# A chunked RWKV-7 scan: wide transposes on VectorE, the last eviction on ScalarE, another order of the first chunks

### Which function is being tuned?

```python
def rwkv7_scan(r, decay, k, v, a_, b_, S0):
    def step(S, inp):
        r_t, w_t, k_t, v_t, a_t, b_t = inp
        sa = jnp.einsum('bhij,bhj->bhi', S, a_t)
        S = S * w_t[:, :, None, :] + sa[..., None] * b_t[:, :, None, :] + v_t[..., None] * k_t[:, :, None, :]
        y = jnp.einsum('bhij,bhj->bhi', S, r_t)
        return S, y
...
def rwkv7_mix(pa, shift_prev, S0, W, l):
...
    y, S = rwkv7_scan(rh, dh, kh, vh, -kk, kk * ah, S0.astype(F32))
```

### Which lines change?

ScalarE evicts all halves of all system blocks. The transposes of the lower diagonal blocks into `elim` and out of it, and those into `T11`, go over all 128 partitions in one instruction each, where two instructions went over 32 partitions each; the rows of the upper blocks in `elim` are then written again by `blocks_in_high`. For chunks 0 to 7 VectorE makes `grams(0)` behind the first transpose out and `bonus_v(0)` behind `corner_out`, and the two transposes into the left half of `Tt` come last. The pieces for chunks 8 to 15 are placed anew in chunks 0 to 7. TensorE puts `keys(0)` and `values(0)` ahead of the corners of chunk 0, and `from_values(0)` between their two parts.

```diff
--- before.py
+++ after.py
@@ -766,9 +766,8 @@
                     for o in range(4):
                         eng.wait_ge(tensor_steps, e.at(f"X{f}{o}"))
                         for h in range(2):
-                            if (f, o, h) != (0, 3, 1):
-                                eng.copy(NX[HEAD[h], f, 8 * o:8 * o + 8, :], bank[4 * h + o][HEAD[h], :].rearrange("p (n s) -> p n s", n=8)
-                                         ).then_inc(scalar_steps, e.step(f"X_ev{f}{o}{h}"))
+                            eng.copy(NX[HEAD[h], f, 8 * o:8 * o + 8, :], bank[4 * h + o][HEAD[h], :].rearrange("p (n s) -> p n s", n=8)
+                                     ).then_inc(scalar_steps, e.step(f"X_ev{f}{o}{h}"))
 
                 eng.wait_ge(tensor_steps, e.at("ctok"))
                 eng.copy(ctok, bank[0][:, 0:64].rearrange("p (m g) -> p m g", m=8)).then_inc(scalar_steps, e.step("ctok_ev"))
@@ -1214,17 +1213,23 @@
                     eng.wait_ge(vector_steps, e.mine())
                     tt(chunks(r_dn(o)), chunks(proj[:, o, :]), steps65(lw[:, o, :, 1:65]), ALU.mult).then_inc(vector_steps, e.step(f"r_down{o}"))
 
-                eng.wait_ge(tensor_steps, e.at("X03"))
-                eng.wait_ge(vector_steps, e.mine())
-                eng.tensor_copy(NX[hi, 0, 24:32, :], bank[7][hi, :].rearrange("p (n s) -> p n s", n=8)).then_inc(vector_steps, e.step("X_ev031"))
-                eng.wait_ge(vector_steps, e.mine())
                 block_rows = lambda h, w: slice(64 * h + 32 * w, 64 * h + 32 * w + 32)
 
-                def blocks_in(f, h, w):
-
-                    r = block_rows(h, w)
+                every = slice(0, 128)
+
+                def blocks_in(f, r, w, name):
+
                     eng.transpose(elim[f][r, :].rearrange("p (s t) -> p s t", s=32),
-                                  NX[r, f, :, 32 * w:32 * w + 32].rearrange("p b s -> p s b")).then_inc(vector_steps, e.step(f"N_in{f}{h}{w}"))
+                                  NX[r, f, :, 32 * w:32 * w + 32].rearrange("p b s -> p s b")).then_inc(vector_steps, e.step(name))
+
+                def blocks_in_low(f):
+
+                    blocks_in(f, every, 1, f"N_low{f}")
+
+                def blocks_in_high(f, h):
+
+                    eng.wait_ge(vector_steps, e.at(f"N_low{f}"))
+                    blocks_in(f, block_rows(h, 0), 0, f"N_high{f}{h}")
 
                 def eliminate(f, first, last):
 
@@ -1232,38 +1237,31 @@
                     for j in range(first, last):
                         left, done = 31 - j, j + 1
                         pr = prod[f][:, 0:left * done].rearrange("p (t s) -> p t s", t=left)
-                        eng.wait_ge(vector_steps, e.mine() if j > first else e.at(f"N_in{f}11") if j == 0 else e.at(f"gone{f}_{j - 1}"))
+                        eng.wait_ge(vector_steps, e.mine() if j > first else e.at(f"N_high{f}1") if j == 0 else e.at(f"gone{f}_{j - 1}"))
                         tt(pr, bcast(N[:, 32 * j + j + 1:32 * j + 32], 2, done), bcast(W[:, j, 0:done], 1, left), ALU.mult).then_inc(vector_steps, e.step())
                         eng.wait_ge(vector_steps, e.mine())
                         tt(W[:, j + 1:32, 0:done], W[:, j + 1:32, 0:done], pr, ALU.add).then_inc(vector_steps, e.step(f"gone{f}_{j}"))
 
-                def blocks_out(f, h, w):
-
-                    r = block_rows(h, w)
+                def blocks_out(f, r, w, name):
+
                     eng.transpose(Tt[r, f, :, :, 32 * w:32 * w + 32].rearrange("p k n t -> p t (k n)"),
-                                  inv[f][r, :].rearrange("p (t s) -> p t s", t=32)).then_inc(vector_steps, e.step(f"T_out{f}{h}{w}"))
-
-                def corner_out(f, h):
-
-                    r = block_rows(h, 0)
-                    eng.transpose(T11[r, f].rearrange("p b s -> p s b"),
-                                  inv[f][r, :].rearrange("p (t s) -> p s t", t=32)).then_inc(vector_steps, e.step(f"T11_out{f}{h}"))
+                                  inv[f][r, :].rearrange("p (t s) -> p t s", t=32)).then_inc(vector_steps, e.step(name))
+
+                def corner_out(f):
+
+                    eng.transpose(T11[:, f].rearrange("p b s -> p s b"),
+                                  inv[f][:, :].rearrange("p (t s) -> p s t", t=32)).then_inc(vector_steps, e.step(f"T11_out{f}"))
 
                 for o in range(4):
-                    eng.wait_ge(scalar_steps, e.at(f"X_ev0{o}{int(o < 3)}"))
+                    eng.wait_ge(scalar_steps, e.at(f"X_ev0{o}1"))
+                blocks_in_low(0)
                 for h in range(2):
-                    for w in range(2):
-                        blocks_in(0, h, w)
+                    blocks_in_high(0, h)
                 eng.wait_ge(pool_steps, e.at("unit1"))
                 eliminate(0, 0, 31)
                 eng.wait_ge(vector_steps, e.mine())
                 eng.wait_ge(pool_steps, e.at("p_end"))
-                for h in range(2):
-                    blocks_out(0, h, 1)
-                for h in range(2):
-                    corner_out(0, h)
-                for h in range(2):
-                    blocks_out(0, h, 0)
+                blocks_out(0, every, 1, "T_out01")
 
 
                 def grams(n):
@@ -1326,33 +1324,34 @@
                         eng.wait_ge(vector_steps, e.at(f"y_n{m - 5}"))
                     tt(heads_of(bv[m % 5][:, :]), heads_of(bank[3][:, :]), bcast(ctok[:, m, :], 2, HD), ALU.mult).then_inc(vector_steps, e.step(f"y_bv{m}"))
 
-                FIRST = (0, 0, 5, 9, 12, 15, 19, 22, 27, 31)
+                FIRST = (0, 0, 5, 9, 12, 15, 19, 23, 27, 31)
                 grams(0)
+                corner_out(0)
                 bonus_v(0)
+                for h in range(2):
+                    blocks_out(0, block_rows(h, 0), 0, f"T_out0{h}0")
                 for n in range(NCH):
                     if n == 0:
                         for o in range(4):
                             eng.wait_ge(scalar_steps, e.at(f"X_ev1{o}1"))
-                        blocks_in(1, 0, 0)
-                        blocks_in(1, 0, 1)
-                    elif n < 5:
+                        blocks_in_low(1)
+                    elif n == 1:
+                        blocks_in_high(1, 1)
+                    elif n < 6:
+                        eliminate(1, FIRST[2 * n - 2], FIRST[2 * n - 1])
+                    elif n == 6:
+                        corner_out(1)
+                    elif n == 7:
+                        blocks_out(1, block_rows(0, 0), 0, "T_out100")
+                    if n + 1 < NCH:
+                        grams(n + 1)
+                    if 0 < n < 5:
                         eliminate(1, FIRST[2 * n - 1], FIRST[2 * n])
                     elif n == 5:
                         eng.wait_ge(vector_steps, e.at("gone1_30"))
-                        blocks_out(1, 0, 1)
-                    elif n < 8:
-                        corner_out(1, 0) if n == 6 else blocks_out(1, 0, 0)
-                    if n + 1 < NCH:
-                        grams(n + 1)
-                    if n == 0:
-                        blocks_in(1, 1, 0)
-                        blocks_in(1, 1, 1)
-                    elif n < 5:
-                        eliminate(1, FIRST[2 * n], FIRST[2 * n + 1])
-                    elif n == 5:
-                        blocks_out(1, 1, 1)
-                    elif n < 8:
-                        corner_out(1, 1) if n == 6 else blocks_out(1, 1, 0)
+                        blocks_out(1, every, 1, "T_out11")
+                    elif n == 7:
+                        blocks_out(1, block_rows(1, 0), 0, "T_out110")
                     if n in NORM_AT:
                         y_norm(NORM_AT[n])
                     if n in SQUARE_AT:
@@ -1368,6 +1367,8 @@
                     tt(St[1 - n % 2], bank[6][:, 256:512].rearrange("p (k t) -> p k t", k=4), St[n % 2], ALU.add).then_inc(vector_steps, e.step(f"S_add{n}"))
                     eng.wait_ge(vector_steps, e.at(f"S_add{n}"))
                     tt(St[1 - n % 2], St[1 - n % 2], bcast(pend[:, :, n], 2, 64), ALU.mult).then_inc(vector_steps, e.step(f"S_new{n}"))
+                    if n == 0:
+                        blocks_in_high(1, 0)
 
                     if n % 2 and n + 1 < NCH:
                         bonus_v((n + 1) // 2)
@@ -1833,8 +1834,7 @@
                         elif o < 3:
                             eng.wait_ge(scalar_steps, e.at(f"X_ev0{o}1"))
                         else:
-                            eng.wait_ge(scalar_steps, e.at("X_ev030"))
-                            eng.wait_ge(vector_steps, e.at("X_ev031"))
+                            eng.wait_ge(scalar_steps, e.at("X_ev031"))
                         for n in range(8 * f, 8 * f + 8):
                             for h in range(2):
                                 last = mm(bank[4 * h + o][HEAD[h], 64 * (n % 8):64 * (n % 8) + 64], a_dn(o)[HEAD[h], tk(n)], b_of(o, n)[HEAD[h]],
@@ -1893,17 +1893,17 @@
                     f, b = n // 8, n % 8
```

(12 more changed lines are left out.)

### What did one profiled run look like?

The page is one execution under the profiler, slowest core; times in us unless marked ns, Lnnn a source line. Parts: engine busy times, 40 slices in busy tenths (PEclk is TensorE's granted clock), DMA queues, the critical chain, the costliest instruction groups (busy, mean ns, idle before and its releaser), DMA issues.

```text
span 3135.0 us, 49241 instructions
## 1 busy us (share of the span) xinstructions
PE 2874.5 (92%) x20846; PEld 2719.0 (87%) x20846; DVE 1453.8 (46%) x2531; ACT 832.1 (27%) x1739; POOL 613.2 (20%) x295
## 2 busy tenths in 40 slices
PE   6998767999899999999999986589899999999997
PEld 6997636878899999999989975378789999999997
DVE  5345658675623222223363465797864222223224
ACT  4112642442311111111321045424332111111112
POOL 2320010023221221222123200100341222221223
PEclk9999966999999999999999998689999999999998
DMA  3111000032211111111121110000331111111111
GB/s 124 57 41 50 1 27 8 19 109 90 68 48 41 43 53 48 48 48 48 64 83 48 34 50 28 7 1 28 119 105 40 54 48 48 48 47 42 41 54 54
DMA packets 56745, 157.86 MB, mean 50 GB/s; under 512 B 9296, under 2 KB 24656, under 8 KB 55760
## 3 DMA queue, kind: packets, MB, share of 16 engines
q1 hardware_dynamic: 53360, 150.50, 15.2%
q0 software_dynamic: 3168, 4.23, 0.5%
HBM read 137.17 MB, written 17.54 MB: 49 GB/s over the span
## 4 chain that ended last, share of the span: by engine, by line
PE 78%; DVE 15%; ACT 4%; issue 3%; DMA 0%; SPq 0%; DVEq 0%; POOL 0%; ACTq 0%
PE bank L1622 21%; PE bank L1624 21%; PE bank L1623 21%; PE bank L1996 1%; PE bank L1992 1%; PE bank L1972 1%; DVE a_stats L1113 1%; PE bank L1887 1%; PE bank L1982 1%; PE bank L1853 1%; PE bank L1795 1%; DVE n_square_sum L1459 1%; DVE act_low L1471 1%; PE bank L1698 1%; DVE c_T L1238 1%
## 5 line engine op out<-in xcount | busy, mean ns | idle before, releaser
L1622 PE MATMUL bank<-act_high,w_high 128*128 128x344 f32 x3504 | 1140.1, 325 | 41.7 <-POOL w_low L505 24.0
L1624 PE MATMUL bank<-act_high,w_low 128*128 128x344 f32 x3504 | 1125.8, 321 | 0.0
L1623 PE MATMUL bank<-act_low,w_high 128*128 128x344 f32 x3504 | 1125.5, 321 | 0.0
L505 POOL TENSOR_TENSOR w_low<-w_raw,w_high 128x1024 fp32r<-128x1024 f32 x206 | 529.5, 2576 | 1678.8 <-ACT w_high L595 1674.6
L1622 PEld LDWEIGHTS bank<-act_high,w_high 128*128 128x128 f32 x3504 | 665.4, 190 | 49.6 <-POOL w_low L505 24.5
L1623 PEld LDWEIGHTS bank<-act_low,w_high 128*128 128x128 f32 x3504 | 664.0, 190 | 4.8 <-issue 2.4
L1624 PEld LDWEIGHTS bank<-act_high,w_low 128*128 128x128 f32 x3504 | 665.0, 190 | 0.0
L1481 DVE TENSOR_TENSOR f_mid<-f_silu,bank 128x344 f32<-128x344 f32 x132 | 67.8, 513 | 851.2 <-PE bank L1624 851.2
L1582 DVE TENSOR_TENSOR resid<-bank,resid 128x344 f32<-128x344 f32 x528 | 270.6, 516 | 209.3 <-PE bank L1624 209.3
L595 ACT CAST w_high<-w_raw 128x1024 fp32r<-128x1024 f32 x206 | 213.8, 1048 | 510.9 <-PE bank L1624 506.9
L1622 PE MATMUL bank<-f_mid_high,w_high 128*128 128x344 f32 x1056 | 341.2, 323 | 4.1 <-DVE resid L1582 4.1
(11 more groups left out here) (283 smaller groups left out, 2946.7 us busy)
## 6 DMA issues: line engine op xcount, KB each, us to landing
w_raw<-wts SPq DMA_DIRECT2D x206, 512.0 KB, 3.6
resid<-x SPq DMA_DIRECT2D x4, 1376.0 KB, 9.9
att_keep<-act_low SPq DMA_DIRECT2D x2, 2064.0 KB, 6.6
act_low<-att_keep POOLq DMA_DIRECT2D x6, 688.0 KB, 5.6
x_keep<-resid SPq DMA_DIRECT2D x3, 1376.0 KB, 5.7
o_y<-resid SPq DMA_DIRECT2D x3, 1376.0 KB, 5.7
resid<-x SPq DMA_DIRECT2D x4, 516.0 KB, 7.5
resid<-x_keep SPq DMA_DIRECT2D x4, 516.0 KB, 6.5
```

Source lines behind the costliest of these rows:

```text
L505: eng.tensor_tensor(wl[s][:, :], raw[s][:, :], wh[s][:, :].bitcast(F32), ALU.subtract).then_inc(w_low, 1)
L1622: mm(out, wh[s][:, wcols], act_h, start=start, stop=False)
L1623: mm(out, wh[s][:, wcols], act_l, start=False, stop=False)
L1624: return mm(out, wl[s][:, wcols], act_h, start=False, stop=stop)
```

### How fast was the old version?

| | before |
|---|---|
| median of 3 runs | 3132.62 us (3131.84 to 3135.17) |
| profiled execution | 3137.46 us, span 3135.0 us |
| TensorE (PE) busy | 2874.5 us, 92% |
| VectorE (DVE) busy | 1453.8 us, 46% |
| ScalarE (ACT) busy | 832.1 us, 27% |
| chain that ended last | PE 78%, DVE 15%, ACT 4%, issue 3% |
| VectorE's elimination of the first eight chunks, first layer | 493.53 to 516.88 us |
| ScalarE's last eviction of a gate product, first layer | starts at 517.27 us, takes 0.45 us |
| TensorE's first Gram products, first layer | 517.77 to 518.93 us |
| granted clock, 485 to 517 us and 556 to 600 us | 0.69 and 1.00 |

### What did the forecast say?

Before each of the two scans TensorE waits for VectorE; 2.6 + 9.3 - 0.5 = 11.4 us per layer, 23 us in all, gave 3110 us. About a third of the possible clock gain made it 3106, range 3095 to 3114.

### Faster or slower?

Change in run time: -0.48%.

| | before | after |
|---|---|---|
| median | 3131.84 us (3126.92 to 3135.17) | 3117.28 us (3115.21 to 3125.91) |
| ratio, 95% interval | | 0.9952, 0.993 to 0.9973 |
| profiled execution | 3137.46 us, span 3135.0 | 3125.91 us, span 3122.5 |

The kernel is 14.6 us faster; 3106 us and a range of 3095 to 3114 were predicted. Executions of one and the same kernel differ by more than that here: those of the kernel before ran from 3125 to 3148 us over this study. So the traces, which show where each microsecond lies, carry more than the medians.

A forecast was written before the change was run, and what follows sets the result against it.

The forecast's parts named there:

- The path: VectorE's work around elimination: 2.6 us less ahead of it; behind it the inverse's first product near +10, not +19.35: 9.3 us.
- The clock: TensorE's first chunks, at 0.50 after the wait: 4 to 6 us per layer gained if it stays up, a third counted.
- Transposes over 128 partitions cost what those over 32 cost: VectorE's transposes around elimination: time goes by elements of a partition, so 128 partitions cost about what 32 do.
- The strongest way to be slower: VectorE's transposes over 128 partitions take four times one over 32, 7.7 us: 5 us more per layer, 3143; slower 0.03.
- Later chunks change little: Chunks behind the first ones: little change, as elimination is only spread differently; no time was booked.
- The gate products as a limit: TensorE's gate products, last eviction at 517.72, could pin the inverse's first product but start earlier too; 0.5 us taken off.

### Why was the prediction wrong?

**The main cause.** The path is shortened as forecast, but TensorE's lower clock, which the prediction booked as a gain of 4 us and nowhere as a cost, takes much of it back, over the first chunks and behind the scans. The front of the scan is the stretch from VectorE's first `neg_kk`, ahead of everything that was changed, to the state of chunk 2. With the clock at 1.00 over chunks 0 to 2 in both kernels (gaps of TensorE filled with products that nobody reads) it takes 122.9 us before the change and 111.9 after: 11.0 us per layer. But in the kernel as changed the clock stood at 0.50 (1.2 GHz) for 20.5 us over its first chunks, in both layers of both recorded executions, and the front took 119.0 to 119.3 us: 7.2 us given back per layer. The kernel before paid 2.7 us for its low stretch where that was 13.6 us long (125.6 us), and 10.5 us where it was 34.1 to 34.2 (133.4). So the front gains 6.6 us where the old low stretch was short and 14.1 where it was long; these are the two layers of the traces first compared.

**The sum of the miss.** 26.6 us were forecast (22.8 of path, about 4 of clock), and the two traced spans differ by 12.5. Of the 14.1 us that are missing the path makes 0.8 (22.0 at equal clock). The clock in the two fronts makes 5.1: all in all it took 1.3 us there, 14.5 paid after the change against 13.2 before, where 3.8 had been counted as gained. The largest part, 8.2 us, was lost outside the fronts, where the prediction had no term: 4.8 us behind the scans and 1.4 in chunks 3 to 15, at low stretches that are longer than before, and 2.0 elsewhere, mainly ahead of the two fronts.

**Transposes over 128 partitions cost what those over 32 cost: right.** 1.91 to 1.98 us each against 1.92 to 2.01. The Trainium skill has it so in "Vector Engine (DVE) Microarchitecture Reference", in the section on the reshape front-end: each bank of 32 channels has a 32x32 reorder array of its own in front. These durations agree: four banks take the time of one. The strongest way to be slower, a fourfold transpose and 3143 us, fell with it.

**The path: right up to the first product with the inverse.** The forecast was 2.6 us ahead of elimination and 9.3 behind it. Elimination ended 2.9 us earlier after `neg_kk`, and the product with the inverse started 9.8 us behind elimination instead of 19.35, which is 9.6 us. The first new state came 13.3 to 13.6 us earlier: 95.2 to 95.5 us against 108.8. The last 1.1 us of that were not forecast: in the kernel before VectorE was still transposing for chunks 8 to 15 when the first state's addition was due. With the wide transposes and the eviction alone the first state came at 101.4 us, so width and order bring about half each.

**"Later chunks change little": wrong by 2.4 us per layer.** At a clock of 1.00 chunks 1 and 2 take 18.2 us in the changed kernel and 15.9 in the one before. It is no new wait: TensorE is busy all through chunk 1 in both (9.5 us with 160 products, 7.6 us with 125). The first state no longer waits for VectorE that long, and TensorE's own work is the limit for what follows. So the forecast sum of 11.4 us per layer came out at 11.0 partly by luck, as 13.4 less 2.4.

**The gate products as a limit: not needed.** The prediction took off 0.5 us because TensorE's gate products might hold up what follows. In the first layer their last eviction ended at 513.15 us, and VectorE's elimination only at 515.0. It was close: in the second layer TensorE waited only 0.53 us for the transposed block.

**The clock: the step that failed.** The prediction read the low stretch of the first layer (530 to 556 us at 0.50) as a cost of the kernel before, took it for both layers, and counted a third of 4 to 6 us per layer as gain. Three things were wrong in that. The size differs by layer and by execution: the kernel before paid 10.5 us in one layer and 2.7 in the other. The wait for VectorE was also cover: in the second layer of the kernel before the stretch at 0.50 was 13.6 us long and TensorE worked in 7.1 of them, so it cost 2.7 us, and taking the wait away laid 20.5 us at 0.50 over work. And what is left of the wait still lets the clock fall: behind its last gate product the changed kernel's TensorE was busy in 3.00 us of the 6 from 514 to 520 us, with gaps of 1.58, 0.48 and 0.94 us, and the clock falls at 520.6 us; in the three other recorded layers gaps of about 1.9 us in all went ahead of the same fall. With seven unused products in those gaps TensorE was busy in 6.00 of the 6 us, the clock stayed at 1.00 over the first chunks in both layers, and the kernel took 3105.5 us, where the changed kernel without them took 3126.6 in the same comparison. Of the 18.5 us between the traces of these two, 12.6 lie in the fronts, and most of the rest behind the scans. The Trainium skill ("TensorE: Matmul & The Clock Gate", the section on what is actually happening) says that the gate has two levels and is set by how busy TensorE has been of late; the records here show only 0.50 and 1.00, and the filling agrees with the second part.

**Behind the scan.** In both traces of the changed kernel, in both layers, a low stretch of 13.6 to 17.1 us begins 2 to 3 us ahead of the scan's last state; in both traces of the kernel before it is 3.4 or 6.8 us long and begins behind that state. Each of the long ones costs 1.6 us behind the state and 0.5 to 0.9 in chunks 3 to 15. The other 1.6 us in the second layer belong to 3.4 us at 0.50 some 51 us behind the state; that one also comes in kernels with the old order, and the change need not be its cause. With the early gaps filled the long stretches were gone (6.8 and 3.4 us), though no instruction there was touched. But the kernel before with too large a fill had one in its second layer, and so had the changed kernel with a tighter fill. What decides which one comes, and how long a low stretch lasts, stays open.

**The size of the result.** 14.6 us between the medians of five executions each, 3.6 us in another comparison. Each execution's mean clock is on record. Of 69 later executions of the kernel before, 43 took 3125 to 3133 us at 0.950 to 0.952, 14 took 3137 to 3141 at 0.946 or 0.947, and 11 took 3146 to 3148 at 0.943 or 0.944. The first trace, with one long low stretch in its fronts, is of the middle group, and the trace with two is of the slowest. So in the fast group, the largest, both are likely short; that is argued from these steps of 8 to 9 us, as no trace of it was taken. It would make 6.6 us the usual gain of a front, less what is lost outside, which fits the 3.6 us. The changed kernel's executions of 3115 us, which make its first median, were not traced either, so where their time went is open.

### What carries over to other kernels?

When a wait of TensorE is shortened, ask what clock the work behind it had, in every layer or repetition, and whether the wait covered a low stretch; the gain is the path's at best, and here the clock took 7.2 of 11.0 us back per layer. Look at the rest of the span too: here 8.2 us were lost outside the stretch that was changed. Short gaps that remain can be filled with unused matmuls cut to fit: gaps of 1.9 to 3.0 us per layer, filled, were worth 21 us in both layers together, but a fill 3.7 us too long ate its own gain, and a tighter one left gaps of 1.0 us in all in one layer, where the clock fell. Before two medians half a per cent apart are compared, take two traces of the same kernel and compare them by stage.

### What did the runs show of the hardware?

- The clock fell without any long idle time, behind three gaps of 1.9 to 3.0 us in all, none longer than 1.58 us. Once low, it stayed at 0.50 for 23.9 us in one layer while TensorE was busy in all of them, and for 34.1 us in other cases.
- The same program with the same work had low stretches of 13.6 and 34.1 us at the same place in two executions, and 7.9 us more time for it.
- A STREAM_TRANSPOSE of 1024 float32 elements per partition took 1.91 us over 128 partitions and 1.92 over 32.
